# Second norm of a decoder layer: squares summed over slices on GpSimd, one statistic matmul per block, one output column later

**Trace summary.** One profiled execution on the slowest core, in us unless ns is written; L12 is line 12 of the kernel. 1 busy time (PEld: TensorE's weight loads), 2 busy tenths in 40 slices (PEclk: granted clock), 3 DMA queues, 4 the chain that ended last, 5 costly groups with the idle time before them and its releaser, 6 DMA issues.

```text
span 1596.7 us, 29101 instructions; the slowest of 8 cores (1578.6 to 1596.7 us)
## 1 busy us (share of the span) xinstructions
PE 1488.8 (93%) x10143; PEld 863.8 (54%) x10143; DVE 1038.1 (65%) x1452; ACT 773.8 (48%) x1211; POOL 766.1 (48%) x618
## 2 busy tenths in 40 slices
PE   0479999999999999999898999999999999999998
PEld 0357777764444444444345677777444444444457
DVE  6556766777776329998125677667777632888645
ACT  3365565645665316665116566655445430544432
POOL 3544564565776436775634444546344441344301
PEclk9989999999999999999999999999999999999999
DMA  9973441038777447664782000002544452644262
GB/s 273 191 179 68 93 62 15 2 52 169 150 153 148 88 104 151 144 150 95 119 136 84 1 2 2 2 2 41 97 74 79 79 91 35 108 75 80 46 176 108
DMA packets 40269, 148.62 MB, mean 93 GB/s; under 512 B 5440, under 2 KB 5824, under 8 KB 38208
## 3 DMA queue, kind: packets, MB, share of 16 engines
q0 software_dynamic: 26304, 90.31, 34.7%
q1 hardware_dynamic: 13392, 54.10, 10.1%
q10 hardware_dynamic: 432, 2.36, 0.4%
HBM read 228.65 MB, written 8.39 MB: 148 GB/s over the span
## 4 chain that ended last, share of the span: by engine, by line
PE 74%; DVE 11%; DMA 6%; ACT 4%; issue 3%; POOL 1%; DVEq 0%; SPq 0%; ACTq 0%; POOLq 0%
PE ps L934 28%; PE ps L727 16%; PE ps L954 11%; PE ps L736 6%; DVE arena L1472 4%; PE ps L1013 3%; DVE arena L1475 3%; DMA arena<-w_in 2%; DVE arena L1474 2%; DMA arena<-ada_w 2%; DMA arena<-w_down 1%; PE ps L714 1%; DMA arena<-ada_t 1%; PE ps L884 1%; PE ps L722 1%
## 5 line engine op out<-in xcount | busy, mean ns | idle before, releaser
L934 PE MATMUL ps<-arena 128*128 128x512 bf16 x2784 | 604.6, 379 | 3.2 <-DVE arena L1475 2.7
L934 PEld LDWEIGHTS ps<-arena 128*128 128x128 bf16 x2784 | 271.0, 98 | 335.6 <-issue 12.2
L606 POOL TENSOR_TENSOR arena<-arena 128x1024 bf16<-128x1024 f32 x88 | 208.1, 2365 | 276.5 <-ACT arena L1231 276.5
L727 PE MATMUL ps<-arena 128*128 128x384 bf16 (+1 forms) x1736 | 294.9, 322 | 1.3 <-ACT arena L1113 1.1
L1472 DVE SCALAR_TENSOR_TENSOR arena<-ps,arena 128x1023 f32<-128x1023 f32 x176 | 225.0, 1279 | 94.2 <-ACT arena L1223 94.1
L1223 ACT ACTIVATE arena<-ps,arena 128x1024 f32<-128x1024 f32 x176 | 212.3, 1207 | 144.8 <-PE ps L934 144.8
L1475 DVE SCALAR_TENSOR_TENSOR arena<-ps,arena 128x1022 f32<-128x1022 f32 x176 | 224.8, 1278 | 9.2
L727 PEld LDWEIGHTS ps<-arena 128*128 128x128 bf16 x1736 | 167.9, 100 | 88.1 <-issue 6.8
L954 PE MATMUL ps<-arena 128*128 128x512 bf16 x924 | 204.1, 383 | 6.7 <-DMA arena<-w_down 6.1
L1491 DVE SCALAR_TENSOR_TENSOR arena<-ps,arena 128x512 f32<-128x512 f32 (+2 forms) x80 | 50.8, 643 | 220.6 <-PE ps L954 160.3
L954 PEld LDWEIGHTS ps<-arena 128*128 128x128 bf16 x924 | 90.8, 99 | 116.5 <-issue 11.5
(11 more groups left out here) (184 smaller groups left out, 1897.9 us busy)
## 6 DMA issues: line engine op xcount, KB each, us to landing
arena<-w_up POOLq DMA_DIRECT2D x88, 512.0 KB, 6.2
arena<-ada_t SPq DMA_DIRECT2D x48, 512.0 KB, 4.1
arena<-w_down POOLq DMA_DIRECT2D x32, 704.0 KB, 8.7
arena<-w_in POOLq DMA_DIRECT2D x16, 644.0 KB, 19.4
arena<-ada_w SPq DMA_DIRECT2D x16, 512.0 KB, 16.4
arena<-ada_w POOLq DMA_DIRECT2D x32, 256.0 KB, 7.6
outT<-arena SPq DMA_DIRECT2D x7, 1024.0 KB, 3.9
arena<-xT SPq DMA_DIRECT2D x6, 1024.0 KB, 8.1
```

The source lines that it names most:

```text
L606: g_act.up(e.tensor_tensor(actb[:, j, :], Y[:, j % 2, 0, :], Y[:, j % 2, 1, :], ALU.mult))
L727: ins = e.matmul(ps[bank][:, 0:c1 - c0], hT[:, c // 2 % 2, k, 128 * (c % 2):128 * (c % 2) + 128], Win[:, k, c0:c1], start=(k == 0), stop=( ...
L934: ins = e.matmul(pair(u)[:, 512 * tb:512 * tb + 512], wu[:, J % 3, k, 128 * q:128 * q + 128], src[:, k, :], start=(k == 0), stop=(k == KC ...
```

**Timings so far.**

| | before |
|---|---|
| time, median of 3 runs | 1596.8 us |
| the profiled execution's own time | 1597.94 us |
| its span, slowest core (core 3) | 1596.7 us |
| spans of the eight cores | 1578.6 to 1596.7 us |
| TensorE matmul busy | 1488.8 us (93%) |
| VectorE busy | 1038.1 us (65%) |
| ScalarE busy | 773.8 us (48%) |
| GpSimd busy | 766.1 us (48%) |
| chain that ended last, by engine | PE 74%, DVE 11%, DMA 6%, ACT 4%, issue 3%, POOL 1% |

**Computes.**

```python
def rms_norm(x, g):
    xf = x.astype(jnp.float32)
    y = xf * lax.rsqrt(jnp.mean(xf * xf, axis=-1, keepdims=True) + EPS)
    return (y * g.astype(jnp.float32)).astype(x.dtype)
...
# each layer, second half:
#   h = RMSNorm(x) * (1 + scale2) + shift2
#   u = h @ W_up ; causal depthwise conv (width 3) ; silu(gate) * value ; @ W_down ; x += gate2 * (...)
```

**Change tried.** For the blocks 4 to 7, GpSimd adds the 8 slices of squares in a tree of three additions (4 + 4, 2 + 2, 1 + 1 slices; the partial sums in float32 in a free part of `h2`, the last one rounded to bf16 into slice 0 of `sq2`). TensorE does one matmul per block in place of eight. The statistic matmul stands behind down column m = 1, 2, 3, 4 (before 0, 1, 2, 3), and VectorE's scale and shift behind m = 2 to 5 (before 1 to 4). ScalarE's part is unchanged.

```diff
+    h2s = arena[:, RA + 8192:RA + 16384].bitcast(F32).rearrange("p (k t) -> p k t", k=KC)[:, :, 128:256]
...
+    def pool_n2sum(e, l, du):
+        n = 8 * l + du
+        s = 3 * (4 * l + du - 4)
+        e.wait_ge(a_n2sq.sem, n + 1)
+        g_n2s.up(e.tensor_tensor(h2s, sq2[:, 0:4, :].rearrange("p k (h t) -> p (k h) t", h=2), sq2[:, 4:8, :].rearrange("p k (h t) -> p (k h) t", h=2), ALU.add))
+        e.wait_ge(g_n2s.sem, s + 1)
+        g_n2s.up(e.tensor_tensor(h2s[:, 0:4, :], h2s[:, 0:4, :], h2s[:, 4:8, :], ALU.add))
+        e.wait_ge(g_n2s.sem, s + 2)
+        g_n2s.up(e.tensor_tensor(sq2[:, 0, :].rearrange("p (h t) -> p h t", h=2), h2s[:, 0:2, :], h2s[:, 2:4, :], ALU.add))
...
             for m in range(8):
+                if hf == 0 and m < 4:
+                    pool_n2sum(e, l, 4 + m)
                 if m + 3 < 8:
...
     def pe_n2(e, l, du):
         n = 8 * l + du
-        e.wait_ge(a_n2sq.sem, n + 1); e.wait_ge(a_n2ln.sem, n)
-        src = nsq[du] if du < 4 else sq2
-        for k in range(KC):
-            ins = e.matmul(ps[3][:, 0:256], onesb, src[:, k, :], start=(k == 0), stop=(k == KC - 1))
+        e.wait_ge(a_n2ln.sem, n)
+        if du < 4:
+            e.wait_ge(a_n2sq.sem, n + 1)
+            for k in range(KC):
+                ins = e.matmul(ps[3][:, 0:256], onesb, nsq[du][:, k, :], start=(k == 0), stop=(k == KC - 1))
+        else:
+            e.wait_ge(g_n2s.sem, 3 * (4 * l + du - 3))
+            ins = e.matmul(ps[3][:, 0:256], onesb, sq2[:, 0, :], start=True, stop=True)
         p_n2st.up(ins)
...
-            if hf == 0 and m < 4:
-                if m == 0:
+            if hf == 0 and 1 <= m < 5:
+                if m == 1:
                     e.wait_ge(v_conv.sem, 44 * r + 44)
-                pe_n2(e, l, 4 + m)
+                pe_n2(e, l, 3 + m)
...
-                if hf == 0 and 1 <= m < 5:
-                    dve_n2(e, l, 3 + m)
+                if hf == 0 and 2 <= m < 6:
+                    dve_n2(e, l, 2 + m)
```

More of the change, by code:

```diff
@@ L353, in build @@
         "v_n2 v_hal v_conv v_dn v_ob")
-    g_h2, g_am, g_zero, g_F, g_ps, g_sqs, g_n1, g_R, g_rbf, g_kp, g_n2, g_act, g_last = sems("g_h2 g_am g_zero g_F g_ps g_sqs g_n1 g_R g_rbf g_kp g_n2 g_act g_last")
+    g_h2, g_am, g_zero, g_F, g_ps, g_sqs, g_n1, g_n2s, g_R, g_rbf, g_kp, g_n2, g_act, g_last = sems("g_h2 g_am g_zero g_F g_ps g_sqs g_n1 g_n2s g_R g_rbf g_kp g_n2 g_act g_last")
     def nn(value):
```

**Estimate beforehand.** TensorE was taken to bound the four down products after each layer's first half. Per layer, 3.2 us gained against 4.9 of waits and some 0.4 more; over two layers 4.2 us slower: 1601.0 us, range 1594.5 to 1605.5.

**Effect.** New time over old: 1.0036, so close to no change.

The changed kernel took 1603.8 us (median of nine runs), the kernel before 1598.4 us beside it. The ratio is 1.0036, 95% interval 1.0026 to 1.0045: slower by 5.8 us (4.2 to 7.2). In some runs of every kernel the cores of one die show a lower granted clock and the time is several per cent longer; the ratios leave those runs out. The profiled execution took 1603.8 us, its slowest core (core 4) 1602.6 us.

The account below looks back on a forecast made before the run.

Parts of the forecast that it names:

- Eight matmuls of 0.87 us become one of 0.11: TensorE's statistics, down products after the first half: three groups of eight shrink to four single matmuls, saving 2.1 us per layer.
- the first block behind them starts sooner: Down block 1 on TensorE, begun near 522.2, can start 1.1 us sooner, after the first residual update near 521.0.
- The first sum is ready long before use: GpSimd's first sum of squares, before the first statistic: ready long before TensorE uses it, so no wait was counted.
- The other three make TensorE wait 2.0, 0.9 and 2.0: Second to fourth statistics: sums behind GpSimd's products come late, so TensorE waits 4.9 us per layer against 3.2 gained.
- the way to the second statistic: From first to second statistic, through ScalarE's part, GpSimd's product and additions: 11.6 us against a block of 9.6.
- The product waits for VectorE's scaling: GpSimd's product k waits for VectorE's use of product k-1, a block later now; it starts 3.65 us behind the block's end.
- Some 0.4 us for restarting TensorE and for VectorE meeting GpSimd: Added loss per layer, beyond 1.7 us, for TensorE's restarts and VectorE and GpSimd working at once: some 0.4 us.
- The weights, issued later by as much as 10 us, still land before their block: Weight loads for later blocks: issued up to 10 us later, they still land in time, so no loss was counted.

**Why the prediction was right, and where its sum was short.**

The main cause of the measured loss: the three additions per block, which take 4.4 us with their waits, stand on GpSimd behind the 4.5 us normalising product of the block before. So the way from the first statistic to the second (2.6 us for ScalarE's part, 4.5 for the product, 4.4 for the additions; with the statistic itself 11.9 by the trace) is longer than a block of down products with its statistic (9.6 us), and the next two ways are too. TensorE, which bounds this stage, waits 2.15, 1.22 and 1.54 us in each layer. The stage, from the first down block to the first up product of the second half, took 71.7 us before and 74.3 to 77.7 after. With the additions left out, so that the norm is taken from one slice of eight, it took 68.5 us; with the same additions put ahead of the product 70.2 to 71.6 us, and the kernel took 0.9964 of the time before instead of 1.0036. In a stage at the full clock the additions cost 5.8 us and their order accounts for 2.7 to 4.1 of these.

Point by point:

- Forecast: Eight matmuls of 0.87 us become one of 0.11, and the first block behind them starts sooner; 3.2 us per layer. Right. With the additions left out the stage shrank from 71.7 to 68.5 us on all cores. Nearly all of it is the shorter statistic (4 x 0.76 us). The 1.1 us that the forecast put on the earlier start were the first of these groups and 0.1 us of waiting.
- Forecast: The first sum is ready long before use. Right: it ends 5 us before its statistic, thanks to the later column. With statistic and scaling one column earlier, where they stood before the change, TensorE waited 5.13 us for it, and the kernel took 1.009 of the time before.
- Forecast: The other three make TensorE wait 2.0, 0.9 and 2.0, together 4.9 us (the way to the second statistic was put at 11.6 us; its terms as written, 0.1, 2.6, 4.5 and 4.3, add up to 11.5). Measured 2.15, 1.22 and 1.54, together 4.9. The mechanism is right, and that the sum agrees to 0.1 us is partly luck: the last wait is smaller than forecast, since the one ahead of it was longer and the block behind that began later.
- Forecast: The product waits for VectorE's scaling, which now comes a block later, and so starts 3.65 us behind the block's end. The wait is real, the reason was put wrongly: statistic and scaling moved by the same column, and the kernel before had the same lag. It was harmless there, because no sum stood behind the product. Counted in both traces from the start of the block plus 9.50 us, the product started 3.8 us behind the block's end before and 4.4 us in the changed kernel (block at 526.88, so its end at 536.38; product at 540.78), since VectorE's eight scalings took 3.31 us instead of 2.71 while GpSimd added.
- Forecast: Some 0.4 us for restarting TensorE and for VectorE meeting GpSimd. This term was too small. In a stage at the full clock the loss is 2.6 us, not 1.7 + 0.4. From the starts of the matmuls the three blocks ahead of the late statistics take 2.30, 1.37 and 1.69 us beyond 9.50, together 5.4, where the trace calls 4.9 idle; and after each wait the next down matmul comes 0.24 us behind the statistic instead of 0.11, 0.4 more. So restarting costs 0.9, where the forecast had 0.4 for this and the meeting of the engines together.
- What the sum left out: the clock. In six of the 16 stages of one execution (eight cores, two layers) the granted clock fell soon after the 2.14 us wait. The next statistic then did not wait, the one behind it waited 3.0 us, and the clock fell again. Each fall cost 1.5 to 1.7 us, and the stage lasted 77.2 to 77.7 us. No run measured the clock by itself. The three kernels in which no statistic waited for an addition (eight matmuls and no additions in the later place; the additions left out; the additions ahead of the product) had no low clock in the stage on any core, and the one with statistic and scaling a column earlier, with waits of 5.1 us, had it in all 16 stages. The Trainium skill, TensorE: Matmul & The Clock Gate, section "What's actually happening", says that the clock has two states and that the choice hangs on how busy TensorE has been recently. The trace agrees: the weight loads come every 0.22 or every 0.43 us, and the second only behind waits, with a granted clock of 0.64 in the mean over 4.8 us after one; but the same wait of 2.14 us had no fall behind it in the other ten stages.
- Forecast: The weights, issued later by as much as 10 us, still land before their block. Right for the down weights in the stage: no wait for a load there, though it was TensorE's own waits that made the room. With the sum put ahead of the product, where these waits are gone and the loads go out as late, they cost 0.6 to 1.9 us a time. Left out of the forecast was a load of up weights 22 us behind the stage of layer 0: in the profiled executions TensorE waited 0.3 to 1.9 us for it on six of eight cores, on six also with the later place alone, without the additions, and on none where statistic and scaling stood a column earlier. Why that load lands late was not tested.

The size: 4.2 us forecast, 5.8 (4.2 to 7.2) measured. The forecast time was 1601.0 us and the measured one 1603.8, of which 1.6 us are the kernel before, at 1598.4 us beside it instead of 1596.8. Two stages at the full clock lose 5.2 us, the stages of the profiled execution 7.6 on the mean core; the measured 5.8 lies between, so the times alone do not tell how much the clock adds. Nor do the cores: the five with a low-clock stage ended at 1598.1 to 1602.6 us and the three without at 1588.6 to 1592.8, but the two slowest of the five also waited 4.5 and 4.3 us in all for up weights, and the cores of the kernel before, without any low clock in the stage, ended as far apart as 1578.6 and 1596.7.

**What to carry to other kernels.**

Work taken off the bounding engine is a gain only if the engine that receives it has room in the loop between two uses, not just idle time: GpSimd was busy 48% of the time, yet 4.4 us more behind a 4.5 us product, with 2.6 us of ScalarE ahead of it, made the loop 11.9 us long against a block of 9.6. Before moving work, add up the chain from one statistic to the next in the program order of the receiving engine; if the sum is too long, try first what needs nothing from the last step, as the squares here, ahead of what does. Then look at what the moved work meets there: VectorE's scalings ran beside the additions and took 6.1 us instead of 2.7. A wait of the matmul engine can cost more than its length: here up to 1.7 us more where the clock fell behind it, and 0.3 us for the restart.

**What the runs showed of the hardware.**

The same wait did different things on different cores. In one execution of the changed kernel the wait of 2.14 or 2.15 us occurred in all 16 stages. In six of them the granted clock fell soon after it, in ten it did not, and the waits of 1.1 to 1.6 us that followed there had no fall behind them. In the stages of the changed kernel and its two variants with additions, each of the 34 waits of 2.4 us or more (up to 5.14) had a fall behind it, six of 17 waits of 2.14 to 2.17 us had one, and no shorter wait did, the longest of these being 2.06 us. That is a count of these three executions and no rule. Windows of the kernel after over the stage of layer 0 (columns as above, the granted clock is the third number from the end), core 0 with no fall and core 5 with two:

```profile
510.00:600.00 90.00, 84.53 (x391) 37.77 (x389) 31.65 (x60) 21.36 (x26) 53.92 (x32) 1.00 0.49 100
...
510.00:600.00 90.00, 84.28 (x375) 37.14 (x374) 30.31 (x55) 20.17 (x25) 53.32 (x31) 0.96 0.45 90
```

VectorE's small operations stretch when GpSimd adds at the same time. Timeline of the kernel after, core 4:

```profile
520.01 2.11 POOL L537 TENSOR_TENSOR arena<-arena 128x1024 f32<-128x1024 bf16 x1 [1.72 <-ACT arena L1098]
520.41 1.77 DVE L1498 TENSOR_TENSOR arena<-arena 128x44 f32<-128x44 f32 x1
522.11 0.19 DVE L1499 TENSOR_TENSOR arena<-arena 128x44 f32<-128x44 f32 x1
```

An addition of 44 elements took 1.77 us and ended with GpSimd's (522.12); the next of the same form took 0.19. With the additions left out the first took 0.19 too. The Trainium skill, SBUF — State Buffer, section "Who interferes with whom", says that a VectorE instruction with two inputs in SBUF contends with a GpSimd instruction that reads SBUF and that the later one waits for the earlier to finish; this trace agrees. The largest stretch here was in VectorE's eight scalings, which read one tensor each and went from 2.7 to 6.1 us when the sums came first. Three of the eight took 2.21, 1.49 and 0.95 us instead of 0.40, and each ended 0.15 us behind one of GpSimd's three additions.
